# Projection by blocks of 512 tokens, with weights loaded again for every block and the convolution read from PSUM

## The chip, the cores and the metric

The program runs on the eight cores of one Trainium2 chip, the same program on each. The metric is the time on the device in microseconds of the slowest core. Each core has a matrix engine (TensorE, PE in the profile), a vector engine (VectorE, DVE), a scalar engine (ScalarE, ACT), GpSimd (POOL), and a sequencer that issues most of the DMAs (SyncE, SP). Each engine works through its own instructions in order and waits on semaphores.

## What is computed

One block of a streaming encoder for 2048 tokens of width 1024 in float32. The change touches the first lines of it: the norm, the projection to 27 chunks of 128 columns, and the short convolution with SiLU on 12 of them.

```python
def rms_norm(x, g):
    y = xf * lax.rsqrt(jnp.mean(jnp.square(xf), axis=-1, keepdims=True) + EPS)
    return (y * g.astype(jnp.float32)).astype(x.dtype)
...
        h = rms_norm(x, norm_mix_g[l])
        proj = h @ w_in[l]
        (qa, ka, va, qi, ki, wi, qb, kb, vb, zb, bb, ab) = jnp.split(proj, SPLIT_POINTS, axis=-1)
...
    qkv = jax.nn.silu(causal_depthwise_conv(jnp.concatenate([q, k, v], axis=-1), conv_w))
...
        x = x + jnp.concatenate([o_a, o_b], axis=-1) @ w_out[l]
        h = rms_norm(x, norm_ffn_g[l])
        x = x + jnp.square(jax.nn.relu(h @ w_ff1[l])) @ w_ff2[l]
    return rms_norm(x, norm_final_g)
```

Each core computes the output of 256 tokens (its own ones, the last of its window), and for that the keys, values and convolved channels of all 2048 tokens.

## The kernel before

The program has three stages with a barrier between them: `norm_and_projection`, `deltanet_and_selection`, `attention_and_mlp`. Only the first is changed. It writes `projT` in DRAM, chunk by chunk, and the second stage reads it.

Precision comes from splitting: a float32 value is rounded to a high part (ScalarE, a Copy to a type that TensorE takes), and the low part is the value less the high part. A chain of matmuls adds high times high, high times low and low times high over eight pieces of 128 rows (lines 314, 315, 316): 24 matmuls in one PSUM bank.

*Tokens.* x comes in eight blocks of 256 tokens (`x_load`, SP, 1 MB each). For each block: ScalarE squares it (line 219), DVE folds the eight pieces into one (180, 181), TensorE sums over partitions with a matmul by ones (296), ScalarE takes the root by logarithm and exponential (240, 243), DVE multiplies by gain and root (189), ScalarE rounds the high part (229), and GpSimd subtracts for the low part (166). High and low parts of all 2048 tokens stay in SBUF (`xh`, `xl`).

*Weights.* Each of the 27 chunks is loaded once (`w_load`, 512 KB), in a ring of three buffers. ScalarE makes the high part (`split_hi`, 225), GpSimd the low part (`split_lo`, 160). The third buffer lies in memory that the tokens use first.

*Chains.* Eleven chunks are wanted for all tokens (four chains of 512 tokens each), sixteen for the core's own tokens only (one chain of 260: 256 and four before them for the convolution): 44 long and 16 short chains. The first two chunks go block by block while the tokens are prepared; after them one chunk after the other, two short ones between the long ones. Two halves of four PSUM banks alternate between chunks.

*Behind the chains.* ScalarE copies each bank to `stage` (279). For a convolution chunk DVE computes four taps over all 2048 columns at once (203 and three times 205), ScalarE applies SiLU (256), and ScalarE's queue stores 1 MB. The other chunks are stored from `stage`.

## Time and profile before

| | us |
|---|---|
| median of 3 runs | 1190.95 |
| lowest and highest | 1190.2, 1190.96 |
| the profiled execution | 1192.69 |
| its span on the slowest core (3) | 1190.6 |
| spans of the eight cores | 1176.7 to 1190.6 |

Busy shares over the span, by the page: TensorE 78%, DVE 60%, ScalarE 48%, GpSimd 39%. HBM read 106.83 MB and written 25.20 MB.

A row by stretches gives the stretch and its length in us, then the busy time and number of instructions of PE, PEld (weight loads of TensorE), DVE, ACT and POOL, then PEclk, the DMA engines' busy share and GB/s. A timeline row gives start and duration in us, engine, line, operation and count. A row of instruction groups gives line, engine, operation, names (out<-in), shape and count, then busy time and the mean of one in ns, then the idle time of its engine before them and what ended it. L314 is line 314 of the kernel before. The granted clock of TensorE (PEclk) is a share of its full 2.4 GHz; 0.50 is 1.2 GHz.

### The profile page before, as it was taken

What the parts mean: (1) busy time and instruction counts of PE and PEld (TensorE: products, weight loads), DVE (VectorE), ACT (ScalarE), POOL (GpSimd) and SP (SyncE); (2) the same over time, 40 slices, a digit from 0 to 9 for tenths busy, and PEclk for the clock granted to TensorE, in tenths of its full rate; (3) what the DMA queues carried; (4) which work ended last, traced back from release to release, by engine and by line L of the source; (5) the groups of instructions that cost most, each with busy time, mean ns of one, the idle gap of its engine ahead of it and who ended that gap; (6) DMA issues with size and microseconds to landing.
All of it is one profiled execution on the core that took longest, in us unless ns stands there. A gap on an engine that the chain in (4) does not pass through costs nothing. (4 is left out here: it accounts for less than half of the span.)

```text
span 1190.6 us, 16351 instructions; the slowest of 8 cores (1176.7 to 1190.6 us)
## 1 busy us (share of the span) xinstructions
PE 929.7 (78%) x5861; PEld 808.1 (68%) x5861; DVE 715.2 (60%) x1145; ACT 571.4 (48%) x953; POOL 464.3 (39%) x617
## 2 busy tenths in 40 slices
PE   0368989999994236887776677774789898999997
PEld 0257878888884214766666577673567688999996
DVE  3873245433330456676999987786788735555543
ACT  3443132322221225566788888722576645445443
POOL 1544112223220348656688866511010033444440
PEclk9979999999997558998899999987899998999999
DMA  5232422333313982224687442200400053555551
GB/s 141 71 106 104 138 93 62 111 113 108 114 63 99 210 229 57 57 68 96 152 230 185 117 113 58 60 21 17 196 18 1 1 163 121 195 178 178 185 190 50
DMA packets 119167, 133.10 MB, mean 112 GB/s; under 512 B 31808, under 2 KB 98848, under 8 KB 116640
## 3 DMA queue, kind: packets, MB, share of 16 engines
q1 hardware_dynamic: 115200, 118.42, 35.0%
q10 hardware_dynamic: 3888, 13.63, 2.9%
q8 instruction: 48, 0.79, 0.3%
q14 instruction: 31, 0.25, 0.1%
HBM read 106.83 MB, written 25.20 MB: 111 GB/s over the span
## 5 line engine op out<-in xcount | busy, mean ns | idle before, releaser
L1333 POOL TENSOR_TENSOR m_wl<-m_raw,m_wh 128x1024 fp32r<-128x1024 f32 x38 | 91.7, 2414 | 247.3 <-ACT m_wh L1490 247.3
L314 PE MATMUL ps<-xh,wh 128*128 128x512 f32 (+1 forms) x480 | 177.7, 370 | 7.7 <-POOL wl L160 5.2
L315 PE MATMUL ps<-xl,wh 128*128 128x512 f32 (+1 forms) x480 | 175.7, 366 | 0.0
L316 PE MATMUL ps<-xh,wl 128*128 128x512 f32 (+1 forms) x480 | 175.5, 366 | 0.0
L160 POOL TENSOR_TENSOR wl<-wraw,wh 128x1024 fp32r<-128x1024 f32 x18 | 49.6, 2755 | 187.2 <-ACT wh L225 187.2
L314 PEld LDWEIGHTS ps<-xh,wh 128*128 128x128 f32 x480 | 92.1, 192 | 23.3 <-POOL wl L160 5.8
L203 DVE TENSOR_SCALAR work<-stage,cw 128x2048 f32<-128x2048 f32 (+1 forms) x12 | 15.3, 1271 | 150.4 <-ACT stage L279 141.4
L315 PEld LDWEIGHTS ps<-xl,wh 128*128 128x128 f32 x480 | 91.9, 191 | 14.5
L316 PEld LDWEIGHTS ps<-xh,wl 128*128 128x128 f32 x480 | 91.7, 191 | 14.5
L1430 PE MATMUL m_ps<-m_ah,m_wh 128*128 128x256 f32 x320 | 93.9, 293 | 3.8 <-DVE m_al L1669 2.9
L1431 PE MATMUL m_ps<-m_al,m_wh 128*128 128x256 f32 x320 | 91.7, 287 | 0.0
L1432 PE MATMUL m_ps<-m_ah,m_wl 128*128 128x256 f32 x320 | 91.7, 287 | 0.0
L1490 ACT ACTIVATE m_wh<-m_raw 128x1024 fp32r<-128x1024 f32 x72 | 75.8, 1053 | 33.0 <-DMA m_raw<-w_units 32.7
L279 ACT ACTIVATE stage<-ps 128x512 f32<-128x512 f32 (+1 forms) x60 | 31.4, 539 | 119.5 <-PE ps L316 113.6
L728 POOL TENSOR_TENSOR g_sol<-g_sol,g_prod 32x14 f32<-32x14 f32 (+6 forms) x224 | 75.4, 337 | 17.6
L205 DVE SCALAR_TENSOR_TENSOR work<-stage,cw,work 128x2048 f32<-128x2048 f32 (+1 forms) x36 | 78.3, 2175 | 1.3
L726 POOL TENSOR_TENSOR g_prod<-g_sys,g_sol 32x14 f32<-32x14 f32 (+6 forms) x224 | 71.9, 321 | 17.5
L1430 PE MATMUL m_ps<-m_th,m_wh 128*128 128x256 f32 x256 | 72.5, 283 | 1.1 <-DVE m_tl L1676 1.1
L1116 DVE TENSOR_SCALAR_CACHE_REDUCE g_junk<-g_vals,g_trial 128x2048 int8<-128x2048 f32 x31 | 72.5, 2338 | 0.1
L1431 PE MATMUL m_ps<-m_tl,m_wh 128*128 128x256 f32 x256 | 72.4, 283 | 0.0
L1432 PE MATMUL m_ps<-m_th,m_wl 128*128 128x256 f32 x256 | 72.4, 283 | 0.0
L1430 PEld LDWEIGHTS m_ps<-m_ah,m_wh 128*128 128x128 f32 x320 | 62.4, 195 | 5.7 <-issue 2.9
(248 smaller groups left out, 2446.6 us busy)
## 6 DMA issues: line engine op xcount, KB each, us to landing
m_raw<-w_units SPq DMA_DIRECT2D x72, 512.0 KB, 4.1
wraw<-w_proj SPq DMA_DIRECT2D x18, 512.0 KB, 3.7
work<-xT SPq DMA_DIRECT2D x8, 1024.0 KB, 8.1
projT<-work ACTq DMA_DIRECT2D x8, 1024.0 KB, 4.1
g_kv<-projT SPq DMA_DIRECT2D x32, 256.0 KB, 5.4
g_rot<-projT SPq DMA_DIRECT2D x41, 128.0 KB, 6.3
g_rot<-projT SPq DMA_DIRECT2D x20, 256.0 KB, 6.2
work<-w_proj SPq DMA_DIRECT2D x9, 512.0 KB, 4.0
```

Of the source, the lines that this page charges most:

```text
L205: ins = nc.vector.scalar_tensor_tensor(out=conv_acc[:, n % 2, 0:w], in0=stage[:, u, first + j:first + j + w], scalar=cw[:, k, j:j + 1], in ...
L314: nc.tensor.matmul(acc, high[:, kc, :], part(xh, kc), start=(kc == 0), stop=False)
L315: nc.tensor.matmul(acc, high[:, kc, :], part(xl, kc), start=False, stop=False)
L316: last = nc.tensor.matmul(acc, low[:, kc, :], part(xh, kc), start=False, stop=(kc == KC - 1))
L726: st.do(nc.gpsimd.tensor_tensor(part, n[:, j + 1:, j:j + 1].to_broadcast(shape), sol[:, j:j + 1, 0:j].to_broadcast(shape), ALU.mult))
L728: ins = nc.gpsimd.tensor_tensor(sol[:, j + 1:, 0:j], sol[:, j + 1:, 0:j], part, ALU.subtract)
L1116: pick.do(nc.vector.tensor_scalar(low, s, own(trial).bitcast(fp32), None, ALU.is_ge, ALU.add, accum_out=own(count)))
L1333: engine.tensor_tensor(wl[:, n % RING, :], raw[:, n % RAW, :], wh[:, n % RING, :].bitcast(fp32), ALU.subtract).then_inc(done, 1)
L1430: nc.tensor.matmul(dst, hi, x_hi, start=first, stop=False)
L1431: nc.tensor.matmul(dst, hi, x_lo, start=False, stop=False)
L1432: return nc.tensor.matmul(dst, lo, x_hi, start=False, stop=last)
L1490: nc.scalar.activation(wh[:, n % RING, :], raw[:, n % RAW, :], ACT.Copy).then_inc(w_hi, 1)
```

## The change

The function is written anew. What it does:

- **Blocks.** Tokens go in blocks of 512 (`TokenPlan`). The stage walks over eight blocks: first all four (last block of tokens first) for the chunks without convolution that all tokens need, then all four again for the eight long convolution chunks; the core's own chunks go with the last block of tokens, five with its first turn and twelve with its second (the first unit of the list is a long one, C_SMALL). A unit is one chain: 7 units for block 0, 3 each for blocks 1 to 3, 8 each for blocks 4 to 6, 20 for block 7, 60 in all.
- **Tokens** are loaded twice, in four groups of 512 KB per block. Their high and low parts live in a ring of 12 pieces of 128x512. In the first turn they are split *before* the root is known: x times gain is split, and DVE multiplies the projected outputs by the root when it empties the bank. In the second turn ScalarE copies the known root of the block into a PSUM bank (`spread_root`), and DVE scales x by gain and root before the split.
- **Weights** are loaded and split again for every block of the second turn: 54 loads in place of 27. Low parts are made by GpSimd, by DVE for the first two and for every third from number 31 on (`by_pool`). Low parts of x are GpSimd's, except for block 0 (DVE).
- **Convolution.** ScalarE makes the tap of the last weight from PSUM (`first_tap`) and keeps the last three columns for the next block (`tails`). DVE adds three taps straight from PSUM and three small ones of 1, 2 and 3 columns from the tails. Five PSUM banks take the chains in turn.
- **Queues.** All stores move from ScalarE's queue to SP's, each 256 KB or 128 KB. Constants and zero fills stand at step 20.

```diff
+        for kind in indexer + own_first + keys_values:
+            self.units.append((len(self.loads), 0, NB - 1, kind in own_first))
...
+        for i in range(1, NB):
+            self.units += [(again + k, i, self.blocks[i], False) for k in range(3)]
+        for i in range(NB, 2 * NB):
+            long = conv(B_HEADS) + conv(2 * B_HEADS)
+            short = own_last if i == 2 * NB - 1 else []
...
+    def splits_at(self, s):
+
+        return [n for n, first in enumerate(self.first_use) if max(first - 2, 0) == s]
...
+            out += [(i, g) for g, at in enumerate((end - 1, end - 1, end, end)) if at == s]
...
-    XB = 256
...
+    XR, WR, RAW, SR, CR, BANKS = 12, 4, 3, 4, 3, 5
...
-        W_RING = 3
...
+        by_pool = lambda n: n % 3 != 2 if n >= 31 else n >= 2
...
+            def w_load(n):
+                if n >= RAW:
+                    wait_low(sp, n - RAW)
+                sp.dma_start(w_raw[:, n % RAW], w_proj[plan.loads[n][1]]).then_inc(w_in[n % RAW], 16)
...
+            for s in range(N):
+                for i, g in plan.groups_at(s):
+                    if i:
+                        x_low(pool, i, g)
+                for n in plan.splits_at(s):
+                    if by_pool(n):
+                        split_low(pool, n)
...
+                    if i < NB:
+                        nc.vector.tensor_scalar(rows, rows, gm[:, k:k + 1], None, ALU.mult).then_inc(scaled, 1)
+                    else:
+                        nc.vector.scalar_tensor_tensor(out=rows, in0=rows, scalar=gm[:, k:k + 1], in1=spread, op0=ALU.mult,
+                                                       op1=ALU.mult).then_inc(scaled, 1)
...
+                for back in range(1, CONV):
+                    skip = 0 if halo else back
                     ins = nc.vector.scalar_tensor_tensor(
-                        out=conv_acc[:, n % 2, 0:w], in0=stage[:, u, first + j:first + j + w], scalar=cw[:, k, j:j + 1],
-                        in1=conv_acc[:, n % 2, 0:w], op0=ALU.mult, op1=ALU.add)
...
+                        out=out[:, skip:w], in0=acc[:, halo + skip - back:halo + w - back],
+                        scalar=cw[:, k, CONV - 1 - back:CONV - back], in1=out[:, skip:w], op0=ALU.mult, op1=ALU.add)
...
+                tail = tails[:, b % 2, k]
+                for back in range(1, CONV):
+                    ins = nc.vector.scalar_tensor_tensor(out=out[:, 0:back], in0=tail[:, CONV - 1 - back:CONV - 1],
+                                                         scalar=cw[:, k, CONV - 1 - back:CONV - back], in1=out[:, 0:back],
+                                                         op0=ALU.mult, op1=ALU.add)
...
+            for s in range(N + 3):
+                if s - 1 in plan.conv_at:
+                    first_tap(s - 1)
+                if s - 1 in plan.by_act_at:
+                    evacuate(s - 1)
+                if s - 2 in plan.conv_at:
+                    silu(s - 2)
```

What stands on DVE from its first instruction (start of the stage), before (`work` is x and its squares, `stage` the normed block):

```order
L180 TENSOR_TENSOR work<-work 128x1024
L180 TENSOR_TENSOR work<-work 128x512
L181 TENSOR_TENSOR work<-work 128x256
L189 SCALAR_TENSOR_TENSOR stage<-work,gm,rstd 128x256 x8
L180 TENSOR_TENSOR work<-work 128x1024
```

and after, from its second (`x_raw` is a group of x, `sq_sum` and `sq` its squares, `xl` and `wl` the low parts of x and of a weight):

```order
L168 TENSOR_TENSOR xl<-x_raw,xh 128x1024
L259 TENSOR_SCALAR x_raw<-x_raw,gm 128x512 x2
L269 TENSOR_TENSOR sq_sum<-sq_sum,sq 128x1024
L168 TENSOR_TENSOR xl<-x_raw,xh 128x1024
L259 TENSOR_SCALAR x_raw<-x_raw,gm 128x512 x2
L269 TENSOR_TENSOR sq_sum<-sq_sum,sq 128x1024
L168 TENSOR_TENSOR xl<-x_raw,xh 128x1024
L259 TENSOR_SCALAR x_raw<-x_raw,gm 128x512 x2
L269 TENSOR_TENSOR sq_sum<-sq_sum,sq 128x1024
L272 TENSOR_TENSOR sq_sum<-sq_sum 128x512
L168 TENSOR_TENSOR xl<-x_raw,xh 128x1024
L156 TENSOR_TENSOR wl<-w_raw,wh 128x1024 x2
```

The root no longer stands between the x load and the split; the low parts of block 0 and of the first two weights come to DVE, and all four groups stand ahead of the first weight's low part.

What stands on DVE for convolution chunks before, late in the stage (2048 columns for a long chunk, 256 for one of the core's own; DVE has nothing else there):

```order
L203 TENSOR_SCALAR work<-stage,cw 128x2048
L205 SCALAR_TENSOR_TENSOR work<-stage,cw,work 128x2048 x3
L203 TENSOR_SCALAR work<-stage,cw 128x256
L205 SCALAR_TENSOR_TENSOR work<-stage,cw,work 128x256 x3
L203 TENSOR_SCALAR work<-stage,cw 128x256
L205 SCALAR_TENSOR_TENSOR work<-stage,cw,work 128x256 x3
```

and after, at the end of block 4, where the scaling of block 5 stands between the taps:

```order
L304 SCALAR_TENSOR_TENSOR conv_out<-tails,cw,conv_out 128x1
L304 SCALAR_TENSOR_TENSOR conv_out<-tails,cw,conv_out 128x2
L304 SCALAR_TENSOR_TENSOR conv_out<-tails,cw,conv_out 128x3
L261 SCALAR_TENSOR_TENSOR x_raw<-x_raw,gm,ps 128x512 x4
L290 SCALAR_TENSOR_TENSOR conv_out<-ps,cw,conv_out 128x511
L290 SCALAR_TENSOR_TENSOR conv_out<-ps,cw,conv_out 128x510
L290 SCALAR_TENSOR_TENSOR conv_out<-ps,cw,conv_out 128x509
L304 SCALAR_TENSOR_TENSOR conv_out<-tails,cw,conv_out 128x1
L304 SCALAR_TENSOR_TENSOR conv_out<-tails,cw,conv_out 128x2
L304 SCALAR_TENSOR_TENSOR conv_out<-tails,cw,conv_out 128x3
L261 SCALAR_TENSOR_TENSOR x_raw<-x_raw,gm,ps 128x512 x4
L290 SCALAR_TENSOR_TENSOR conv_out<-ps,cw,conv_out 128x511
```

One unit's convolution is now six operations on 512 columns or fewer, and four scalings of x stand ahead of the taps at each of a block's last two units.

What stands on GpSimd before, from its first working instruction (the eight in a row are the low parts of x):

```order
L160 TENSOR_TENSOR wl<-wraw,wh 128x1024 x2
L166 TENSOR_TENSOR xl<-stage,xh 128x8x256 x8
L160 TENSOR_TENSOR wl<-work,wh 128x1024
L160 TENSOR_TENSOR wl<-wraw,wh 128x1024 x2
L160 TENSOR_TENSOR wl<-work,wh 128x1024
```

and after, from the same place to the first units of block 4:

```order
L156 TENSOR_TENSOR wl<-w_raw,wh 128x1024 x5
L168 TENSOR_TENSOR xl<-x_raw,xh 128x1024 x2
L156 TENSOR_TENSOR wl<-w_raw,wh 128x1024
L168 TENSOR_TENSOR xl<-x_raw,xh 128x1024 x2
L156 TENSOR_TENSOR wl<-w_raw,wh 128x1024 x2
L168 TENSOR_TENSOR xl<-x_raw,xh 128x1024 x10
L156 TENSOR_TENSOR wl<-w_raw,wh 128x1024
L168 TENSOR_TENSOR xl<-x_raw,xh 128x1024 x2
L156 TENSOR_TENSOR wl<-w_raw,wh 128x1024 x7
L168 TENSOR_TENSOR xl<-x_raw,xh 128x1024 x2
```

Low parts of x now come in pairs between those of weights, through the whole stage.

## Rows read from the trace of the kernel before

**Rows 1.** Median span and mean granted clock of each die.
```profile
die 0 (median of its cores): 1183.9 us, clock 0.927
die 1 (median of its cores): 1182.9 us, clock 0.925
```

**Rows 2.** Busy time by stretches of core 3.
```profile
0.00:51.00 51.00, 3.88 (x7) 1.76 (x8) 29.01 (x36) 18.91 (x16) 17.34 (x13) 1.00 0.39 105
51.00:107.00 56.00, 42.60 (x155) 33.15 (x156) 38.47 (x52) 21.51 (x19) 27.35 (x6) 0.88 0.25 73
107.00:160.00 53.00, 53.00 (x234) 43.87 (x235) 10.35 (x4) 12.44 (x19) 9.73 (x4) 1.00 0.40 136
107.00:367.40 260.40, 255.13 (x1296) 218.01 (x1296) 93.39 (x48) 73.73 (x98) 64.76 (x25) 0.99 0.31 108
370.00:1190.60 820.60, 628.06 (x4405) 555.20 (x4405) 554.37 (x1009) 456.86 (x820) 354.82 (x574) 0.91 0.41 116
```

**Rows 3.** Timeline of ScalarE at the stage's end: start, duration, what, idle before.
```profile
334.13 0.60 ACT L279 ACTIVATE stage<-ps 128x512 f32<-128x512 f32 x1 [4.84 <-PE ps L316]
...
367.38 0.39 ACT L279 ACTIVATE stage<-ps 128x260 f32<-128x260 f32 x1 [2.46 <-PE ps L316]
...
370.04 1.28 ACT L913 ACT_TABLE_LOAD   x1 [2.27 <-PEq L80]
```

**Rows 4.** Instruction groups by shape, whole span: the first of three matmul lines.
```profile
L314 PE MATMUL ps<-xh,wh 128*128 128x512 f32 x352 | 141.7, 403 | 7.7 <-POOL wl L160 5.2 <-POOL xl L166 2.6
...
L314 PE MATMUL ps<-xh,wh 128*128 128x260 f32 x128 | 36.0, 281 | 0.0
```

**Rows 5.** Busy time in a short stretch near the start.
```profile
8.00:10.00 2.00, 0.00 (x0) 0.00 (x0) 0.00 (x0) 0.00 (x0) 0.00 (x0) 1.00 0.98 210
```

**Rows 6.** DVE groups by shape, then two lines (duration ns min/median/max).
```profile
L203 DVE TENSOR_SCALAR work<-stage,cw 128x2048 f32<-128x2048 f32 x8 | 10.3, 1286 | 141.4 <-ACT stage L279 141.4
L180 DVE TENSOR_TENSOR work<-work 128x1024 f32<-128x1024 f32 x8 | 9.8, 1220 | 15.0 <-ACT work L219 15.0
...
L1230 DVE SCALAR_TENSOR_TENSOR g_relu<-g_ps,g_gg,g_aq 128x512 f32<-128x512 f32 x2 | 1.5, 750 | 2.3 <-ACT g_relu L1046 2.3
...
L1212 DVE TENSOR_TENSOR g_Z<-g_Z,g_ps x16: 680/688/689, 478.0 to 805.1; 128x512 f32<-128x512 f32 x16
...
L1118 DVE SCALAR_TENSOR_TENSOR g_trial<-g_drop,g_trial x31: 159/160/2265, 574.5 to 777.1; 128x1 int32<-128x1 int32 x31
```

**Rows 7.** ScalarE and GpSimd groups by shape, whole span.
```profile
L1333 POOL TENSOR_TENSOR m_wl<-m_raw,m_wh 128x1024 fp32r<-128x1024 f32 x38 | 91.7, 2414 | 247.3 <-ACT m_wh L1490 247.3
...
L225 ACT ACTIVATE wh<-wraw 128x1024 fp32r<-128x1024 f32 x18 | 19.1, 1059 | 8.4 <-ACT work L256 6.1 <-ACT stage L279 1.2 <-issue 1.1
```

**Rows 8.** Timeline of TensorE in its first chain, which starts at 51.41 us.
```profile
54.33 0.63 PE L314 MATMUL ps<-xh,wh 128*128 128x512 f32 x1
54.76 0.51 PE L315 MATMUL ps<-xl,wh 128*128 128x512 f32 x1
```

**Rows 9.** Timeline of ScalarE, DVE and GpSimd early in the stage.
```profile
12.51 1.91 ACT L219 ACTIVATE work<-work 128x2048 f32<-128x2048 f32 x1 [10.49 <-DMA work<-xT]
...
22.07 3.80 POOL L160 TENSOR_TENSOR wl<-wraw,wh 128x1024 fp32r<-128x1024 f32 x1 [20.60 <-ACT wh L225]
22.45 3.97 DVE L180 TENSOR_TENSOR work<-work 128x1024 f32<-128x1024 f32 x2
...
35.73 9.59 POOL L166 TENSOR_TENSOR xl<-stage,xh 128x2048 fp32r<-128x2048 f32 x2
36.35 4.60 DVE L181 TENSOR_TENSOR work<-work 128x256 f32<-128x256 f32 x1
```

**Rows 10.** DMAs to the end of the stage: total; issues, KB each, us to landing.
```profile
DMA packets 19231, 37.80 MB, mean 102 GB/s; under 512 B 1424, under 2 KB 14352, under 8 KB 17808
...
wraw<-w_proj SPq DMA_DIRECT2D x18, 512.0 KB, 3.7
work<-xT SPq DMA_DIRECT2D x8, 1024.0 KB, 8.1
```

More of the change, by code:

```diff
@@ L66, in norm_and_projection @@
-    kinds = every[:2]
-    for n, kind in enumerate(every[2:]):
-        kinds += [kind] + (own[2 * n - 2:2 * n] if n else [])
-    assert len(own) == 2 * len(every[3:])
-    N = len(kinds)
-    conv_order = [c for c, kind in enumerate(kinds) if kind[0] == "conv"]
-    conv_at = {c: n for n, c in enumerate(conv_order)}
-    spans = lambda c: NB if kinds[c][3] == "all" else 1
-    chains = [(c, tb) for tb in range(NB) for c in range(2)] + [(c, tb) for c in range(2, N) for tb in range(spans(c))]
@@ L75, in norm_and_projection @@
-    chain_at = {x: n for n, x in enumerate(chains)}
-    evac_at = {x: n for n, x in enumerate((c, tb) for c in range(N) for tb in range(spans(c)))}
-    last_of = lambda c: spans(c) - 1
-    bank_user = lambda c, tb: next((x, tb) for x in range(c - 2, -1, -2) if tb < spans(x))
-    ss_bank = lambda b: 2 * NB - 2 + b % 2
+    N, NX, NB = len(plan.units), len(plan.blocks), plan.NB
+    XR, WR, RAW, SR, CR, BANKS = 12, 4, 3, 4, 3, 5
     with ExitStack() as ctx:
@@ new lines, in _ @@
+            x_load(0, 0)
+            w_load(0)
+            sp.dma_start(gm[:, :], a["g_mix"]).then_inc(gains_in, 16)
+            for g in range(1, 4):
+                x_load(0, g)
+            w_load(1)
+            w_load(2)
+            sp.dma_start(cw[:, :, :], a["conv_w"]).then_inc(const_in, 16)
+            n = RAW
+            for s in range(N + 3):
+                while n < len(plan.loads) and plan.first_use[n] - 4 <= s:
+                    w_load(n)
+                    n += 1
+                for i in range(1, NX):
+                    if s == plan.x_first[i - 1]:
+                        for g in range(4):
+                            x_load(i, g)
+                if s == 20:
+                    for name in "ident triu strict upper_far off16".split():
+                        sp.dma_start(early[name][:, :], a[name]).then_inc(early_in, 16)
@@ L196, in _ @@
[L196 to L204 removed]
+            dve.wait_ge(gains_in, 16)
@@ new lines, in _ @@
+            for s in range(N + 2):
+                if s - 1 in plan.by_dve_at:
+                    evacuate(s - 1)
+                for i, g in plan.groups_at(s):
+                    scale(i, g)
+                    if i < NB:
+                        add_squares(i, g)
+                    if i == 0:
+                        x_low(dve, i, g)
+                if s - 1 in plan.conv_at:
+                    taps(s - 1)
+                for n in plan.splits_at(s):
+                    if not by_pool(n):
+                        split_low(dve, n)
@@ new lines, in project @@
+            def project(u):
+                n, i, b, is_own = plan.units[u]
+                wait_low(pe, n)
+                if u >= BANKS:
+                    bank_free(u - BANKS)
+                w = width(u)
+                acc, high, low = acc_of(u), wh[:, n % WR], wl[:, n % WR]
+                for k in range(KC):
+                    if u == plan.x_first[i] and k % 2 == 0:
+                        wait_x_low(pe, i, k // 2)
+                    part = lambda x: x[:, x_slot(i, k), 512 - w:512]
+                    nc.tensor.matmul(acc, high[:, k, :], part(xh), start=(k == 0), stop=False)
+                    nc.tensor.matmul(acc, high[:, k, :], part(xl), start=False, stop=False)
+                    last = nc.tensor.matmul(acc, low[:, k, :], part(xh), start=False, stop=(k == KC - 1))
+                    if u == plan.x_last[i] and k < XR - KC:
+                        last.then_inc(x_free, 1)
```

444 lines of the change are left out of this document (255 added, 189 removed).

## The prediction

> **What bounds the kernel now.** I read the spans of the cores first [rows 1]: the two dies agree within 1 us, and the slowest core, core 3, spans 1190.6 us; the execution it belongs to took 1192.7 us, 1.7 us above the median of the runs shown (1190.95 us). The sum below is made on core 3 and against that execution, and its difference is then laid on the median. The changed function is the first stage of the program and ends in a barrier: ScalarE's table load of the next stage starts at 370.0 us [rows 3]. So the question is only when that barrier comes. What follows (820 us [rows 2]) is the same code on the same data, and I cost it at nothing.
>
> In the table by stretches [rows 2] the reader is to see three regimes. Up to 51 us TensorE has done nothing but sums of squares. From 51 to 107 us it is busy 42.6 of 56 us at a granted clock of 0.88. From 107 to 367 us it is busy all but 5.3 us. The matmul groups [rows 4] say how much work that is: 44 chains of 24 matmuls 512 wide and 16 chains of 24 matmuls 260 wide. ScalarE empties each chain as it ends, so its copy and the idle time ahead of it give the pace of a chain [rows 3]: 4.84 + 0.60 = 5.44 us for a long chain, 2.46 + 0.39 = 2.85 us for a short one. Work on TensorE: 44 x 5.44 + 16 x 2.85 = 285.0 us. The last chain ends at 367.4 us, so **82.4 us are lost**, nearly all at the start: each 256-token block walks x load, squares, sum, root, scaling, high part, low part before the next moves on, and the projection has to wait for four of them. This 82.4 us is all that the change can win, and TensorE's work does not change (the same 60 chains, the same widths).
>
> **The change, part by part.**
> *Start.* The first matmul no longer waits for the root (it multiplies the outputs instead), only for high and low parts of gain times x. The first loads: with several outstanding, 1 MB of x landed so that ScalarE began at 12.5 us [rows 9], with transfers at 210 GB/s [rows 5]. Half the size first puts the first group at about 8.5 us and the four groups at 2.5 us intervals (0.52 MB / 210 GB/s) to 16.5 us. DVE is the longest queue behind them: per group two gains at 0.48 us (a quarter of the 1.29 us at 2048 wide, plus the 0.16 us that the smallest operation takes [rows 6]), one addition of squares at 1.22 us, one low part at 1.22 us [rows 6]; four groups and a ScalarE step of 1.06 us [rows 7] in the first end at about 26.0 us, and the low part of weight 0 stands behind them all: 27.3 us, first matmul 27.5. TensorE comes from idle, and its first matmuls run 0.42 us apart [rows 8] in place of 5.44 / 24 = 0.23, as before from 51.41 to 54.76 us (1.2 GHz of 2.4): 8 matmuls, plus 1.6 us; the sum of squares behind the first unit costs about 1.1 us. The seven units of block 0 (3 long, 4 short, 27.7 us) end at 58.0 us. **Loss so far 30.2 us.** Weights 3 to 6 come 4 us after the buffer is free and don't hold it up.
>
> *Blocks 1 to 3 before the convolution* (three units, 16.3 us each). Their preparation is a ring: root of block i, two squares, gain, high and low parts of block i+1, the last of which TensorE needs at three quarters of its first chain. Root two ScalarE steps of 0.7 us (a 512-wide bank copy takes 0.60 [rows 3]), squares and high parts 1.06 each, low parts on GpSimd 2.4 us each [rows 7]. Here two engines share something: in [rows 9] GpSimd's 2.4 us operation takes 3.80 when DVE's 128x1024 addition runs inside it, and a DVE addition of 0.42 us takes 4.60 while GpSimd works on a 4.7 us one. So DVE's operations with both inputs in SBUF, and its gain multiplications, exclude GpSimd's. Per block DVE has 8 x 0.48 + 3 x 1.22 + 0.69 = 8.2 us of those and GpSimd 4 x 2.44 = 9.8: 18.0 us, more than the 16.3 of TensorE. Walking the ring gives 19.4 us per block, and 21.0 for the first, which also has three weights to split: **loss 4.7 + 3.1 + 3.1 = 10.9 us.** Bounds: 0 (nothing collides) and 6 us more (each block at 21.3 us, its 2.9 MB at the 136 GB/s of the busiest stretch of [rows 2]). I take the ring's value.
>
> *Blocks 4 to 6* (eight convolution units each, 43.5 us). DVE: three taps from PSUM at 0.75 us, which GpSimd does not disturb: the addition with one input in PSUM took 680 to 689 ns in all its 16 instances [rows 6], in stages where GpSimd was busy 355 of 820 us [rows 2]. Three small head taps on 1 to 3 columns at 0.16 us each plus the wait for one GpSimd operation, about 2.1 us at most (159 to 2265 ns for a 128x1 operation of that kind [rows 6]). Scaling 8 x 0.75 / 8. In all 2.25 + 0.5 + 0.3 (gaps) + 0.75 = 3.8 us undisturbed, 5.0 to 5.4 with the wait, of 5.44: it just fits (I take 5.0, because after one wait GpSimd is idle until ScalarE feeds it), and five PSUM banks cover a lag. GpSimd: a weight 2.5 and half a low part 1.2, 3.7 us. ScalarE: tap and SiLU 0.6 each [rows 3], weight 1.06, share of x 0.6, in all 3.2 us. SP: a weight of 512 KB must land within 11 us of its issue; rows say 3.7 [rows 10]. The head of a block is where it is late: DVE does four scalings ahead of the taps in two steps running (3.0 us each), so ScalarE's high parts and GpSimd's queue of two low parts and a weight end 1 to 2 us after TensorE wants them. I get 2.8 us at block 4 and 2.5 at each of the next three: **loss 10.3 us** (0 if the banks hide it, 20 if each costs 5).
>
> *Block 7* (8 long, 12 short, 20 weights). A unit lasts 3.9 us on average and needs a weight each: 134 GB/s and stores on top, against 210 seen [rows 5]. The three raw buffers allow 6.5 us from issue to landing; weights took 3.7 in the median [rows 10]. **Loss 5 us**, between 0 and 15.
>
> *End.* Now: 367.38 us to 370.04 is 2.7 us [rows 3]. After: the last but one unit needs three taps of 0.48 and a SiLU of 0.4 (as the 260-wide copy), then two stores in a row from SP: **3.3 us.**
>
> Traffic rises by 27 weights of 0.52 MB and a second x of 8.4 MB: the stage moves 37.8 MB now, 102 GB/s [rows 10], and would move 60.3 MB, 175 GB/s.
>
> *A rule beside the rows.* The Trainium skill ("SBUF — State Buffer", section "Who interferes with whom") says that DVE and GpSimd take one port pair as an exclusive lock, that a DVE operation with two SBUF inputs blocks for the whole GpSimd instruction, and that one with at most one SBUF input does not. [rows 9] and [rows 6] agree for both kinds. By that rule every head tap may be blocked, and the result is that of rival C below; by the 160 ns median of [rows 6] alone they would cost 0.5 us a unit and nothing on the path.
>
> **Sum.** 285.0 + 30.2 + 10.9 + 10.3 + 5.0 = 341.4 us for TensorE's end, 344.7 for the barrier, against 370.0: 25.3 us less. 1192.7 - 25.3 = 1167.4 us for the profiled execution, 1.7 less for the median: **1166 us**.
>
> **Rivals.**
> (A) *The overlap is as good as drawn*: no collisions, banks hide the heads of blocks. Only the start (30.2) and sums of squares (3 x 1.1) are lost: 318.5 + 3.3 = 321.8, 48 us less: 1143 us. For it: waits on GpSimd in the dense stretch were 5.2 us in total [rows 4]. Against it: the 18.0 us of exclusive work in a 16.3 us block.
> (B) *Streaming is late.* Three raw buffers are too few where units are short: were landing 8.5 us, each three weights of block 7 would be 2 us late, 13 us in all, and blocks 1 to 3 run at 21.3 us (+6 us): 25.3 - 19 = 6 us less, 1185 us. For it: 8.1 us for 1 MB of x [rows 10]. Against: those are twice as large.
> (C) *DVE becomes the bound by its head taps*, and the kernel is slower. GpSimd has 1.5 operations per unit, 3.7 us; if DVE waits for all of them, a long unit takes 3.8 + 3.7 = 7.5 us on DVE against 5.44, on 32 units 66 us: 1232 us at the worst. It decides from 5.44 + 25.3 / 32 = 6.2 us per unit. I put this rival at 6.6 us, where DVE waits for three quarters of GpSimd's time: 32 x (6.6 - 5.44) = 37 us, 1166 + 37 = 1203 us. For it: 2265 ns for a 128x1 operation. Against: its median is 160, and after one wait the next small operations follow at once while GpSimd has yet to be fed by ScalarE.
>
> **Chances.** Forecast (1153 to 1179) 0.48; A 0.15; B 0.19; C 0.14; the losses of blocks 1 to 7 (26.2 us) doubled, which is an even result, 0.04. Range 1143 to 1192: it takes in A, B and the bounds above (1166 + 6 + 10 + 10), and leaves out C and the far ends. A measurement can tell about 0.2% (2.4 us) from no change: faster by more 0.80, within 0.04, slower 0.16.
>
> **What the profile after would show.** First projection matmul at 27 to 28 us (later: DVE's queue or loads); block 0 done near 58; 19 to 20 us between the sums of squares of blocks 1 to 3, with TensorE waiting for GpSimd's low part of x; in blocks 4 to 6 stalls only at block heads; head taps (128x1 to 128x3) mostly 0.16 us with one long one per unit; barrier near 345 us. The prediction is wrong if TensorE waits inside blocks 4 to 6 (C), if ScalarE waits for landings of weights (B), or if the span after the barrier differs from 820 us.

## The result: the changed kernel is slower

The changed kernel took 1219.22 us in the median against 1190.95 us of the kernel before, a ratio of 1.0235 with a 95% interval of 1.0193 to 1.0278. The prediction had been 1166 us, with a range of 1143 to 1192 us: it forecast a gain of 25 us where the kernel lost 28. The profiled execution took 1222.13 us. In some executions the cores of one die show a lower granted clock and take longer; the ratios leave these out, the medians do not.

The first thing to read is where the time went: into the changed stage or into what follows it. The first fence is the span of each core of the changed kernel, the second its busy time by stretches of the slowest core (core 1): ahead of the first projection matmul, block 0, blocks 1 to 3, blocks 4 to 6, block 7, and all after the next stage's table load.

```profile
core 0: 1194.2 us, clock 0.920
core 1: 1220.3 us, clock 0.909
core 2: 1194.3 us, clock 0.923
...
die 0 (median of its cores): 1200.8 us, clock 0.920
die 1 (median of its cores): 1211.9 us, clock 0.918
```

```profile
0.00:25.20 25.20, 0.00 (x0) 0.00 (x1) 13.37 (x18) 12.47 (x12) 2.13 (x9) 1.00 0.51 147
25.20:59.00 33.80, 31.26 (x171) 26.60 (x171) 14.39 (x15) 13.16 (x14) 19.84 (x9) 1.00 0.70 210
59.00:128.70 69.70, 60.44 (x223) 44.96 (x223) 42.64 (x47) 30.16 (x33) 40.47 (x16) 0.90 0.45 132
128.70:302.00 173.30, 146.66 (x576) 113.07 (x576) 121.02 (x153) 63.53 (x104) 82.76 (x35) 0.93 0.50 154
302.00:388.00 86.00, 83.15 (x480) 72.96 (x480) 52.86 (x84) 38.74 (x64) 33.53 (x14) 0.96 0.53 155
392.20:1220.30 828.10, 637.11 (x4405) 562.34 (x4405) 554.73 (x1009) 456.17 (x820) 354.29 (x574) 0.89 0.43 115
```

The table load starts at 392.2 us, 22.2 us later than in [rows 3], in place of 25.3 us earlier. After it come 828.1 us against 820.6 in [rows 2], but that is a matter of which core is looked at: over the 8 cores, the table load comes at 365.2 us before and 389.2 after, and what follows takes 818.3 and 818.7 us. So **the stage lost 24 us and the rest nothing** in the mean of the cores. The slowest core lost more, 29.7 us (1190.6 to 1220.3), because the cores lie further apart: it is 12.5 us above their mean now and was 7.1 above it before. The loss is easy to see in the fourth line above: 24 long chains of blocks 4 to 6 are 24 x 5.44 = 130.6 us of work and took 173.3 us, at a granted clock of 0.93. The kernel before had TensorE busy 255 of 260 us once it was under way [rows 2].

What TensorE waited for stands in the waits of the changed kernel up to 400 us (total us, times, longest):

```profile
ACT tails L368 <- DMA projT<-conv_out: 61.8, 16, 11.2
...
ACT conv_out L383 <- DVE conv_out L304: 39.2, 17, 4.6
...
PE ps L460 <- DVE wl L156: 25.2, 1, 25.2
PE ps L460 <- POOL wl L156: 25.2, 12, 6.3
...
PE ps L460 <- POOL xl L168: 15.8, 12, 3.1
```

TensorE waits for GpSimd's low part of a weight: the first 25.2 us are the start, and the other 25.2 us are 12 waits inside the blocks, one of them 6.3 us long. GpSimd in its turn waits for ScalarE's high part. And ScalarE has a wait that my prediction does not contain at all: 61.8 us in 16 waits at line 368, its first instruction of a unit, **for the landing of a DMA, the store of an earlier convolution**. The timelines of one such place, block 5, which began at 184.58 us (start, duration, instruction, idle before), ScalarE first, then the DMA issues of SP, TensorE, and GpSimd:

```profile
195.20 1.04 ACT L358 ACTIVATE wh<-w_raw 128x1024 fp32r<-128x1024 f32 x1
206.14 0.17 ACT L368 ACTIVATE tails<-ps 128x3 f32<-128x3 f32 x1 [9.90 <-DMA projT<-conv_out]
...
207.30 1.05 ACT L358 ACTIVATE wh<-w_raw 128x1024 fp32r<-128x1024 f32 x1
```

```profile
184.93 0.44 SPq L190 DMA_DIRECT2D projT<-conv_out  x1
194.38 0.33 SPq L182 DMA_DIRECT2D w_raw<-w_proj  x1
194.75 2.95 SPq L177 DMA_DIRECT2D x_raw<-xT  x4
197.75 0.62 SPq L190 DMA_DIRECT2D projT<-conv_out  x1
```

```profile
210.83 0.80 PE L460 MATMUL ps<-xh,wh 128*128 128x512 f32 x1 [4.96 <-POOL wl L156]
```

```profile
187.28 4.73 POOL L168 TENSOR_TENSOR xl<-x_raw,xh 128x1024 fp32r<-128x1024 f32 x2 [2.76 <-ACT xh L352]
191.98 2.37 POOL L156 TENSOR_TENSOR wl<-w_raw,wh 128x1024 fp32r<-128x1024 f32 x1
...
208.43 2.34 POOL L156 TENSOR_TENSOR wl<-w_raw,wh 128x1024 fp32r<-128x1024 f32 x1 [9.72 <-ACT wh L358]
```

The buffers of the convolutions' results form a ring of three. ScalarE's first tap of a convolution writes the buffer from which the third convolution before it is stored, so it waits until that store has landed. The store stands in SP's queue behind the weight load of the same step, which waits for GpSimd's low part of an earlier weight (194.38, right behind GpSimd's instruction of 191.98), and at the head of a block also behind the four loads of the next x, 2 MB (194.75). It was issued at 197.75 us and ScalarE went on at 206.14. In those 9.90 us ScalarE makes no high part, so GpSimd idles, and TensorE stands still for 4.96 us when its prepared weights are used up. Then its first matmul takes 0.80 us in place of 0.40 [rows 4]: the granted clock from 210.8 to 216.2 us is 0.50, the lower of its two levels (1.2 GHz of 2.4). From the start of its first matmul to that of its 24th this unit took 7.99 us against 5.37 in the next one. A stall of 5 us cost 7.6.

### The profile page after: what moved, and what is told of

The parts are those of the page before. It is cut to its first block and busy times, and to the rows that moved or that the text cites. A ratio compares the mean times of both kernels' runs of the same rounds, so it can differ in the third digit from the quotient of the medians.

```text
span 1220.3 us, 16851 instructions; the slowest of 8 cores (1194.2 to 1220.3 us)
## 1 busy us (share of the span) xinstructions
PE 958.6 (79%) x5853; PEld 819.9 (67%) x5853; DVE 799.0 (65%) x1323; ACT 615.0 (50%) x1048; POOL 533.1 (44%) x654
## 5 line engine op out<-in xcount | busy, mean ns | idle before, releaser
L460 PE MATMUL ps<-xh,wh 128*128 128x512 f32 (+1 forms) x480 | 187.7, 391 | 66.5 <-DVE wl L156 25.2
L461 PE MATMUL ps<-xl,wh 128*128 128x512 f32 (+1 forms) x480 | 181.9, 379 | 0.0
L462 PE MATMUL ps<-xh,wl 128*128 128x512 f32 (+1 forms) x480 | 181.6, 378 | 0.0
L156 POOL TENSOR_TENSOR wl<-w_raw,wh 128x1024 fp32r<-128x1024 f32 x44 | 106.0, 2418 | 146.0 <-ACT wh L358 146.0
L290 DVE SCALAR_TENSOR_TENSOR conv_out<-ps,cw,conv_out 128x511 f32<-128x511 f32 (+3 forms) x108 | 77.6, 719 | 72.7 <-ACT conv_out L369 70.2
L461 PEld LDWEIGHTS ps<-xl,wh 128*128 128x128 f32 x480 | 94.9, 198 | 17.2 <-issue 1.5
L462 PEld LDWEIGHTS ps<-xh,wl 128*128 128x128 f32 x480 | 94.6, 197 | 17.2
L168 POOL TENSOR_TENSOR xl<-x_raw,xh 128x1024 fp32r<-128x1024 f32 x28 | 72.3, 2602 | 52.7 <-ACT xh L352 52.7
L872 POOL TENSOR_TENSOR g_sol<-g_sol,g_prod 32x14 f32<-32x14 f32 (+6 forms) x224 | 72.2, 323 | 17.5
L304 DVE SCALAR_TENSOR_TENSOR conv_out<-tails,cw,conv_out 128x1 f32<-128x1 f32 (+2 forms) x96 | 71.1, 740 | 3.4
```

Source lines behind the costliest of these rows:

```text
L156: engine.tensor_tensor(wl[:, n % WR], w_raw[:, n % RAW], wh[:, n % WR].bitcast(fp32), ALU.subtract).then_inc(done, 1)
L290: ins = nc.vector.scalar_tensor_tensor(out=out[:, skip:w], in0=acc[:, halo + skip - back:halo + w - back], scalar=cw[:, k, CONV - 1 - back ...
L460: nc.tensor.matmul(acc, high[:, k, :], part(xh), start=(k == 0), stop=False)
L461: nc.tensor.matmul(acc, high[:, k, :], part(xl), start=False, stop=False)
L462: last = nc.tensor.matmul(acc, low[:, k, :], part(xh), start=False, stop=(k == KC - 1))
```

## The experiments

All times named "table load" are the start of the next stage's table load, mean of the 8 cores of the profiled execution. Blocks are counted from the first matmul of one to that of the next (block 7 to the end of its last), means over the cores too (us). The time is the median, and the ratio is to executions of the kernel before made beside each kernel, whose medians were 1190.95 to 1198.17 us: times of two rows are therefore compared by their ratios.

| kernel | block 0 | 1, 2, 3 | 4, 5, 6 | 7 | table load | after it | time, ratio to before |
|---|---|---|---|---|---|---|---|
| before | | | | | 365.2 | 818.3 | 1190.95 |
| changed | 34.2 | 23.3, 21.9, 22.9 | 54.0, 59.3, 58.8 | 85.8 | 389.2 | 818.7 | 1219.22, 1.0235 |
| ring of 6 | 33.9 | 23.1, 22.3, 22.8 | 47.9, 50.8, 50.8 | 83.5 | 364.4 | 819.7 | 1202.03, 1.0027 |
| store first | 34.3 | 23.2, 22.3, 23.0 | 50.8, 53.2, 50.8 | 83.3 | 369.7 | 816.6 | 1202.22, 1.0049 |
| both | 34.3 | 23.4, 22.2, 22.8 | 47.6, 49.9, 50.2 | 83.7 | 363.3 | 820.8 | 1198.70, 1.0014 |
| ring, no head taps | 33.9 | 23.1, 22.1, 23.0 | 48.1, 47.9, 47.5 | 81.1 | 355.8 | 817.5 | 1191.37 (the profiled execution) |
| ring, fused gain | 31.9 | 23.5, 17.7, 18.5 | 47.1, 49.7, 49.9 | 83.4 | 352.8 | 824.0 | 1186.21, 0.9933 |
| ring, spread x | 35.8 | 18.1, 22.1, 22.8 | 49.1, 49.9, 48.9 | 80.9 | 356.9 | 817.8 | 1196.62, 0.9983 |
| ring, fused, spread | 31.6 | 20.1, 17.7, 18.5 | 48.9, 50.0, 49.8 | 83.0 | 350.3 | 820.4 | 1185.76, 0.9898 |
| ring, tails in PSUM | 34.5 | 23.2, 22.1, 22.8 | 47.0, 47.0, 47.0 | 81.1 | 355.1 | 822.3 | 1189.29, 0.9942 |
| all four | 31.8 | 20.6, 17.7, 18.5 | 46.6, 44.8, 44.8 | 79.5 | 335.2 | 820.4 | 1172.38, 0.9786 |

What follows the table load varies by some us from run to run and core to core without a pattern, which is why the mechanisms are judged by the table load and the kernels by their ratio.

Some of these means hold something that is not the edit's. In the executions of ring of 6, store first, and ring without head taps (and of the kernel with moved buffers below), cores 6 and 7 had a granted clock of only 0.81 from 130 to 260 us, and with ring, fused and spread cores 4 and 5 had 0.81 from 260 to 345 us. Cores 0 and 6 with the ring of 6:

```profile
130.00:260.00 130.00, 123.32 (x503) 96.72 (x502) 108.53 (x137) 55.74 (x90) 73.06 (x31) 0.96 0.63 193
...
130.00:260.00 130.00, 126.14 (x475) 102.70 (x474) 105.11 (x130) 53.94 (x89) 69.86 (x30) 0.81 0.60 182
```

Over the other six cores the table load comes at 362.1 us with the ring of 6, 369.1 with store first, 353.1 without head taps and 348.3 with ring, fused and spread. Where it matters, both figures are given below.

**The ring of stores.** The landing theory says that the wait ends either with more buffers or with the store earlier in SP's queue. Three kernels: six buffers in place of three,

```
-    XR, WR, RAW, SR, CR, BANKS = 12, 4, 3, 4, 3, 5
+    XR, WR, RAW, SR, CR, BANKS = 12, 4, 3, 4, 6, 5
```

> The ring of convolution outputs grows from 3 to 6 buffers, nothing else. Theory S (stores): in the changed kernel ScalarE's first tap waits for the landing of the store three convolutions earlier (16 waits, 61.8 us on core 1), and that store is queued on SP behind x loads and behind a weight load that itself waits for GpSimd. Then blocks 4 to 6 (58 us each on core 1, 44.8 us at the pace of the chains) fall to 48 to 51 us each, the wait vanishes, and the stage ends 20 to 30 us earlier. Theory L (lock): the head taps with both inputs in SBUF wait for GpSimd and make DVE late (2.0 to 2.4 us per unit, 4.9 us at block heads); then only the wait's name changes and the stage gains under 8 us.

three buffers, but the store of a step ahead of its loads,

```
             for s in range(N + 3):
+                if 0 <= s - 3 < N:
+                    store(s - 3)
                 while n < len(plan.loads) and plan.first_use[n] - 4 <= s:
...
-                if 0 <= s - 3 < N:
-                    store(s - 3)
```

> On SP each step issues its store ahead of the weight load and the x loads of that step; three buffers. Theory S: the store no longer stands behind the x loads (8.3 us to land behind 2 MB) nor behind the weight load's wait for GpSimd, so the waits of the first tap fall from 61.8 us to under 25 and the stage ends 10 to 25 us earlier. If the wait comes from the landing time alone and not from the place in the queue, it gains under 5 us. Theory L: under 5 us.

and both edits together.

> Six buffers and the store ahead of the loads in each step of SP. If both only removed one wait (the first tap for a landed store), this is within 2 us of the ring of 6 alone (barrier at 364 us, mean of cores). If the late weight loads behind the stores also count, blocks 4 to 6 gain 1 to 3 us each, or lose as much because weights now stand behind stores that wait for SiLU.

The ring alone takes the table load from 389.2 to 364.4 us, **24.8 us** (27.1 on the six cores), nearly all in blocks 4 to 6 (172.1 to 149.5 us). ScalarE's first instruction of a unit no longer waits for the landing of a store on this kernel's slowest core (core 6); it now waits for TensorE, as it should:

```profile
ACT tails L368 <- PE ps L462: 67.6, 22, 6.3
...
ACT conv_out L383 <- DVE conv_out L304: 48.6, 21, 4.6
```

The order alone gives 19.5 us (20.1 on the six cores), and both together 1.1 us more than the ring (1.2 less against its six cores): the same wait, reached from two sides. So the mechanism is shown: a wait for a landing on a ring too short, made long by what stands ahead of the store in SP's queue. With the ring the kernel is even with the one before (1.0027, interval 0.9979 to 1.0075), not faster.

**The head taps and GpSimd's lock.** My rival C was that DVE's head taps, with both inputs in SBUF, wait for GpSimd's instructions. To price it I left the head taps out of the ring-of-6 kernel (they compute the first three columns of each 512-token block from the tail of the block before; without them these columns lack those terms):

```
-                tail = tails[:, b % 2, k]
-                for back in range(1, CONV):
-                    ins = nc.vector.scalar_tensor_tensor(out=out[:, 0:back], in0=tail[:, CONV - 1 - back:CONV - 1],
...
```

> On top of the ring of 6, the three head taps of each long convolution unit are left out, so the first three columns of each block lack them. It prices everything that the head taps cost, their waits for GpSimd included. Theory L (DVE's head taps behind GpSimd are what is left): blocks 4 to 6 fall from 49.8 us each (mean of cores) to 46 or less, the barrier from 364 to 352 or less. Against it: if block heads are late because of GpSimd's own queue (two low parts of x and one of a weight), they stay within 1.5 us of 49.8.

The table load came 8.6 us earlier (355.8, or 353.1 against 362.1 on the six cores), short of the 352 that I had expected: on the six cores each of blocks 4 to 6 still takes 47 us, 2.2 more than its eight chains. A later run has the head taps back, but with the tails in two PSUM banks that are free from block 4 on, so that each has one operand in PSUM:

```
+        tails = ps[:, 5:7, 0:3 * B_HEADS * (CONV - 1)].rearrange("p u (k j) -> p u k j", k=3 * B_HEADS)
...
+                elif u in plan.long_at and plan.long_at[u] % (2 * B_HEADS) == 0:
+                    act.wait_ge(conv_done, n)
```

> The changed kernel with six convolution buffers, and the block tails kept in two free PSUM banks (5 and 6, free once the sums of squares are done) instead of SBUF, so that each head tap has one operand in PSUM and one in SBUF, as the three long taps have; ScalarE's first tail copy of each block waits for the head taps of the unit before. Theory (head taps with two SBUF operands wait for GpSimd's instructions, those with a PSUM operand don't): the head taps take about 0.3 us each, also beside GpSimd, three of them 0.9 us instead of up to 4.9; the table load comes near the 355.8 us of the kernel that left the head taps out, 355 to 359 us, instead of 364.4, and the time is 1191 to 1196 us. Rival (what holds the head taps is their place behind other work or their tiny shape, not GpSimd): they keep 0.5 to 1.4 us each and the table load stays at 362 to 366 us.

DVE's groups by shape from 130 to 345 us (count, then busy us and mean ns), ring of 6 first, then with the tails in PSUM; the long taps stand beside them:

```profile
L304 DVE SCALAR_TENSOR_TENSOR conv_out<-tails,cw,conv_out 128x1 f32<-128x1 f32 x30 | 43.7, 1458 | 1.1
L290 DVE SCALAR_TENSOR_TENSOR conv_out<-ps,cw,conv_out 128x510 f32<-128x510 f32 x30 | 22.5, 749 | 1.1
...
L304 DVE SCALAR_TENSOR_TENSOR conv_out<-tails,cw,conv_out 128x2 f32<-128x2 f32 x30 | 17.0, 568 | 1.1
...
L304 DVE SCALAR_TENSOR_TENSOR conv_out<-tails,cw,conv_out 128x3 f32<-128x3 f32 x30 | 11.0, 367 | 1.1
```

```profile
L292 DVE SCALAR_TENSOR_TENSOR conv_out<-ps,cw,conv_out 128x510 f32<-128x510 f32 x31 | 23.2, 749 | 1.1
...
L308 DVE SCALAR_TENSOR_TENSOR conv_out<-ps,cw,conv_out 128x3 f32<-128x3 f32 x31 | 6.8, 221 | 1.1
L308 DVE SCALAR_TENSOR_TENSOR conv_out<-ps,cw,conv_out 128x2 f32<-128x2 f32 x31 | 6.8, 219 | 1.1
L308 DVE SCALAR_TENSOR_TENSOR conv_out<-ps,cw,conv_out 128x1 f32<-128x1 f32 x31 | 6.8, 219 | 1.1
```

The same three operations on the same few columns take 1458, 568 and 367 ns with the tail in SBUF and 219 to 221 ns with it in PSUM, beside the same GpSimd work; the long taps take 749 ns in both. The table load came at 355.1 us, as without head taps: **the lock cost 9 us**, and all of it goes. Blocks 4 to 7 together say it without the two cores at 0.81: 231.2 us with the ring of 6, 222.4 without head taps, 222.2 with the tails in PSUM. No run has the tails in PSUM with the ring of three. The time is 1189.29 us, 0.9942 (0.9920 to 0.9964) of the kernel before. By the rule that the Trainium skill gives ("SBUF — State Buffer", section "Who interferes with whom"), a DVE instruction with two SBUF inputs contends with a GpSimd instruction that reads SBUF, and one with at most one, outside the 2-port modes, does not; these rows agree.

Where the lock bites is seen in the kernel with ring, fused gain and spread x. DVE and GpSimd on core 0 in the last unit of block 5, where x for block 6 is prepared (TensorE's next chain began at 211.85 after a wait of 1.63 us):

```profile
204.49 1.40 DVE L268 SCALAR_TENSOR_TENSOR x_raw<-x_raw,gm,ps 128x512 f32<-128x512 f32 x2
205.81 2.31 DVE L298 SCALAR_TENSOR_TENSOR conv_out<-ps,cw,conv_out 128x511 f32<-128x511 f32 x3
208.16 3.91 DVE L312 SCALAR_TENSOR_TENSOR conv_out<-tails,cw,conv_out 128x1 f32<-128x1 f32 x3
211.99 1.40 DVE L268 SCALAR_TENSOR_TENSOR x_raw<-x_raw,gm,ps 128x512 f32<-128x512 f32 x2
```

```profile
207.07 2.41 POOL L175 TENSOR_TENSOR xl<-x_raw,xh 128x1024 fp32r<-128x1024 f32 x1 [2.77 <-ACT xh L366]
209.44 2.36 POOL L157 TENSOR_TENSOR wl<-w_raw,wh 128x1024 fp32r<-128x1024 f32 x1
```

From the first gain to the next, 204.49 to 211.99, it is 7.50 us: gains 1.40, long taps 2.31, head taps 3.91, held until GpSimd's two instructions (2.41 and 2.36 us) are through. That is above TensorE's pace of 5.6 us; where DVE has no gains and GpSimd one instruction, it is under it. So the lock decides at the heads of blocks and hides elsewhere.

**Blocks 1 to 3.** Here the changed kernel took 69.7 us on core 1, where I had 59.8. DVE and GpSimd at the end of block 2, where x for block 3 is prepared, and after them DVE at the start of the program:

```profile
104.68 1.21 DVE L269 TENSOR_TENSOR sq_sum<-sq_sum,sq 128x1024 f32<-128x1024 f32 x1
105.81 3.00 DVE L259 TENSOR_SCALAR x_raw<-x_raw,gm 128x512 f32<-128x512 f32 x2
```

```profile
105.93 2.60 POOL L168 TENSOR_TENSOR xl<-x_raw,xh 128x1024 fp32r<-128x1024 f32 x1 [1.46 <-ACT xh L352]
109.99 2.88 POOL L168 TENSOR_TENSOR xl<-x_raw,xh 128x1024 fp32r<-128x1024 f32 x1 [1.46 <-ACT xh L352]
```

```profile
13.71 0.88 DVE L259 TENSOR_SCALAR x_raw<-x_raw,gm 128x512 f32<-128x512 f32 x2
```

Two gain multiplications take 3.00 us beside a GpSimd instruction and 0.88 us at the start, where GpSimd has none. The gain reads one tensor from SBUF, not two, and is held all the same, so counting inputs is not enough to tell which operation is held. In an otherwise unchanged ring-of-6 kernel, I had ScalarE apply the gain as it writes the high part and DVE make the low part in one operation, so that neither GpSimd nor a gain multiplication stands in the preparation of x in blocks 0 to 3:

```
+                    last = nc.scalar.activation(xh[:, at + k], x_raw[:, g, k], ACT.Copy, scale=gm[:, 2 * g + k:2 * g + k + 1])
...
+                    last = nc.vector.scalar_tensor_tensor(out=xl[:, at + k], in0=x_raw[:, g, k], scalar=gm[:, 2 * g + k:2 * g + k + 1],
+                                                          in1=xh[:, at + k].bitcast(fp32), op0=ALU.mult, op1=ALU.subtract)
```

> On top of the ring of 6, in the first turn ScalarE applies the gain while it rounds, and DVE makes the low part of x in one operation (x times gain less high), so that GpSimd touches no x there and DVE has no gain multiplication. My theory is that blocks 1 to 3 (23.1, 22.3, 22.8 us against 16.8 of TensorE) are bound by a ring in which DVE's gains and GpSimd's low parts exclude each other: they fall to 17 to 19 us each, the barrier comes 10 to 15 us earlier. Rival: they are bound by the landing of x (the four groups are asked for one by one as the last block's low parts end); then they stay above 21 us.

Blocks 2 and 3 fell from 22.3 and 22.8 us to 17.7 and 18.5 (three chains of 5.6 are 16.8), block 0 by 2.0 (after a first matmul 1.2 us later), block 1 not at all; the table load came 11.6 us earlier (9.3 against the six cores), and the kernel was 0.7% faster than the one before: 0.9933 (0.9904 to 0.9962). The landing of x, the rival, would have kept these blocks above 21 us. But the edit takes away the collision and GpSimd's own 2.4 us for each low part at once, and what each of them cost is not shown.

**Spreading the preparation of x.** The x groups of a block are prepared two and two in the last two units of the block before. With 16 in place of 12 column blocks of x in SBUF they can be one in each of four units:

```
-            out += [(i, g) for g, at in enumerate((end - 1, end - 1, end, end)) if at == s]
+            early = i == 1 or i > self.NB
+            out += [(i, g) for g, at in enumerate((end - 3, end - 2, end - 1, end) if early else (end - 1, end - 1, end, end)) if at == s]
```

> The changed kernel with six convolution buffers (as the run with the ring of six) and 16 instead of 12 column blocks of x in SBUF, so that the four x groups of block 1 and of blocks 5 to 7 are prepared one in each of the last four units of the block before, instead of two and two in its last two. Theory: what is left of the loss in blocks 4 to 6 with the ring of six (47.9, 50.8 and 50.8 us, mean of 8 cores, against 8 chains of 5.60 us = 44.8) is the bunching of gain, high part and low part of x behind one another on VectorE, ScalarE and GpSimd in the last two units, with the head taps caught behind the two GpSimd low parts. Spread over four units, blocks 5 and 6 take 45.5 to 47 us and the table load comes at 352 to 357 us instead of 364.4; the time is 1190 to 1195 us beside 1202 of the ring of six. Rival: the loss is that of the head taps against every GpSimd operation, wherever it stands; then moving the groups only moves it, blocks 5 and 6 stay at 50 to 51 us and the table load stays at 362 to 366 us.

> Both: the fused gain of blocks 0 to 3 (ScalarE applies the gain as it writes the high part, VectorE makes the low part in one operation, GpSimd does none of it) and the x groups spread over four units, with six convolution buffers. Theory: the parts add. The fused kernel had its table load at 352.8 us with 23.5, 17.7, 18.5 us in blocks 1 to 3 and 49.7, 49.9 in blocks 5 and 6; spreading takes 3 to 4 us off each of blocks 5, 6 and the head of 7, and up to 5 off block 1, so the table load comes at 335 to 343 us and the time is 1168 to 1178 us, ratio to before 0.980 to 0.988. Rival (every GpSimd operation costs the head taps, wherever it stands): table load 350 to 353 us and about 1186 us, as the fused kernel.

The first kernel's table load came at 356.9 us, the edge of the 352 to 357 expected, but by other blocks than I had said: block 1 gained 5.0 us and block 7 2.6, while block 0 lost 1.9 and block 4 1.2, and blocks 5 and 6, where I had expected 4 to 5 us each, gained only 0.9 and 1.9. I had expected 335 to 343 us for the second kernel. It came at 350.3 (348.3 on six cores) with 1185.76 us, which are the rival's numbers, 350 to 353 and about 1186: block 1 gained 3.4 us and blocks 5 and 6 nothing. Each unit with an x group still has two GpSimd instructions to wait for, as the rows above show; the wait was only moved.

**All four together.** If that reading is right, freeing the head taps must now give more than the 9.3 us that it gave alone, as four units per block are bound by them.

> All four together: six convolution buffers, fused gain in blocks 0 to 3, x groups spread over four units, tails in PSUM. Theory: in the kernel with the first three, the unit with an x group took 7.49 us because VectorE's round was gain 1.40, long taps 2.31 and head taps 3.91 us; with head taps of 0.9 us the round is 4.6 us, under TensorE's 5.60 us, so blocks 5 and 6 take 44.8 to 46 us instead of 50.0 and 49.8, and block 4 and the head of block 7 lose 2 to 4 us each less. Table load 333 to 338 us instead of 350.3, time 1168 to 1174 us, ratio to before 0.978 to 0.985. Rival: TensorE is then held by something else at the same place (the low parts of weights behind those of x on GpSimd, 2 x 2.4 us per unit), blocks 5 and 6 stay above 48 us and the table load above 345 us.

The table load came at 335.2 us, 15.1 us earlier (13.1 against the six cores), where the tails in PSUM alone had given 9.3 (7.1); blocks 5 and 6 take 44.8 us each, 8 x 5.60, so TensorE does not wait there at all. The stretches of its slowest core (core 6), blocks 4 to 6 and block 7:

```profile
115.00:251.00 136.00, 134.38 (x574) 107.57 (x574) 85.04 (x165) 66.94 (x109) 87.96 (x38) 1.00 0.65 196
251.00:331.00 80.00, 80.00 (x484) 71.10 (x483) 41.10 (x73) 35.58 (x60) 29.70 (x13) 1.00 0.62 165
```

The kernel took 1172.38 us, a ratio of 0.9786 (0.9764 to 0.9809) to the one before: 2.1% faster than it and, by the ratios (0.9786 / 1.0235), 4.4% less than the change as it was made. The four gains apart (24.8, 11.6, 7.5, 9.3) sum to 53.2 us and together give 54.0, as if they simply added; on the cores that kept their clock they are 27.1, 9.3, 5.2 and 7.1, in sum 48.7 us, so together they give 5 us more than apart.

**The pace of a chain.** All kernels of the new form run a long chain in 5.60 us, those of before in 5.44 [rows 3]. No other engine and no DMA is needed for that: with VectorE, ScalarE and GpSimd all idle the matmuls start 0.233 us apart on core 1 of the changed kernel (122 pairs) and 0.227 on core 3 of the kernel before (350 pairs), and with no DMA under way the changed kernel has 0.233 as well (200 pairs). In the last kernel ScalarE's first instruction of each unit shows it:

```profile
212.78 0.16 ACT L391 ACTIVATE ps<-ps 128x3 f32<-128x3 f32 x1 [3.38 <-PE ps L486]
...
218.38 0.16 ACT L391 ACTIVATE ps<-ps 128x3 f32<-128x3 f32 x1 [3.38 <-PE ps L486]
...
223.98 0.16 ACT L391 ACTIVATE ps<-ps 128x3 f32<-128x3 f32 x1 [3.38 <-PE ps L486]
```

I moved all buffers by 32 bytes in SBUF, in the ring-of-6 kernel.

```
+        sb("pad", [P, 8])
```

> On top of the ring of 6, all buffers of the stage lie 32 bytes further on. A long chain paces 5.60 us in every kernel of the new form on every core, and 5.44 us before, with the same 24 matmuls. If the place of the operands in SBUF sets it, the pace changes with 32 bytes (before, the token buffer began at 32 modulo 64 bytes, now at 0); if not, it stays 5.60.

The pace stayed at 5.60 us, the table load at 364.8 us and the time at 1205.18 us (one execution). That excludes this one placement and nothing more; the cause stays open.

## Why the prediction was wrong, step by step

On core 1 the barrier came at 392.2 us where I had 344.7. The 47.5 us between them, by my own terms:

*TensorE's work, 285.0 us.* The chains run at 5.60 and 2.88 us in place of 5.44 and 2.85: 44 x 0.16 + 16 x 0.03 = 7.5 us. A pace read from the kernel before was carried over as if it were a constant. It is contained in the differences below.

*Start, block 0 done at 58.0 us.* Measured 59.0, by two misses that cancel. The first matmul came at 25.2 where I had 27.5, and block 0 then took 33.8 us where I had 30.5: 0.6 of that is the pace, and 1.6 and 0.9 are waits for GpSimd's low parts of weights. The first of them was late because ScalarE had waited 6.3 and 0.9 us for the landings of two weights, of which I had written that they "don't hold it up":

```profile
43.09 1.06 ACT L358 ACTIVATE wh<-w_raw 128x1024 fp32r<-128x1024 f32 x1 [6.30 <-DMA w_raw<-w_proj]
...
46.65 0.50 PE L460 MATMUL ps<-xh,wh 128*128 128x512 f32 x1 [1.64 <-POOL wl L156]
```

*Blocks 1 to 3, 59.8 us.* Measured 69.7: **9.9 us**. The mechanism was the one named, gains and additions of DVE against GpSimd's low parts, and the size was off. I took a gain as 0.48 us and added exclusive times up to 18.0 us per block. The rows show that a pair of gains lies between GpSimd's instructions and takes 3.00 us in place of 0.96, on the path of the ring from block to block. TensorE then waits at three quarters of each block's first chain, up to 3.1 us at a time (the last row of the waits above), and comes back at the lower clock: 0.90 granted over these blocks. I had the clock in the term for the start and nowhere else. I had also named the rule on SBUF inputs without its exception for the 2-port modes, but I did count the gains among the operations that are held.

*Blocks 4 to 6, 138.4 us* (130.6 of chains, 2.8 and twice 2.5 at their heads). Measured 173.3: **35 us, and this is the step that failed.** Over the 8 cores the figure is 172.1, 33.7 above mine. 22.6 of these are the ring of stores (172.1 to 149.5; 24.5 on the six cores, 147.6). I listed SP's duty as "a weight of 512 KB must land within 11 us" and "five PSUM banks cover a lag"; the convolution's result buffers, of which there are three, I did not count, nor that the wait for a landing stands in ScalarE's queue, ahead of the high parts that TensorE lives on. I costed this wait at nothing and gave no reason. The kernel before has such a wait already, of ScalarE for the landing of a store, 5.9 us in all:

```profile
L279 ACT ACTIVATE stage<-ps 128x512 f32<-128x512 f32 x44 | 25.3, 598 | 108.3 <-PE ps L316 102.4 <-DMA projT<-stage 5.9
```

8.5 us are the head taps (149.5 to 141.0; 6.6 on the six cores). With the ring of 6 the three took 2.4 us a unit in the mean (1458, 568 and 367 ns), where my 5.0 us allows 1.7. I took DVE's unit at 5.0 us "because after one wait GpSimd is idle until ScalarE feeds it": true in the middle of a block, wrong at its head, where three GpSimd instructions follow one another (187.28 to 194.35 above). The last 2.6 are less than the changed pace, 24 x 0.16 = 3.8; so my 2.5 to 2.8 us for the head of a block stands, once the two waits are gone.

*Block 7 and the end.* 86.0 us on core 1 against my 85.3, and 4.2 against 3.3. That the sum is near is luck. With all four edits the block takes 79.5 us, and its chains alone are 79.4 (8 x 5.60 and 12 x 2.88), so the landings of weights, for which I had 5.0, cost nothing that shows there. In their place stand the stores (2.3 us, 85.8 to 83.5 in the means), the head taps (2.4, to 81.1), the pace (1.6) and some 1.7 at the head, for which I had 2.5.

*What follows the barrier.* Costed at nothing; the means are 818.3 and 818.7 us. Right.

*The rivals.* C (1203 us, 0.14) had the right sign, but that is no merit of its mechanism, which is real and worth 9 us, not 37: it was not what made the kernel slower. B was about landings too, but of weights and x; a weight landed in 4.9 us in the median, and the landing that mattered was the store's. The case that decided was not among my rivals, and with 0.80 on faster I was far too sure: both sides of the forecast rested on the same list of waits, and a wait missing from the list was missing from the bounds.

## What to carry to other kernels

When a change makes one engine wait for a buffer, count every ring on that engine's path, the result buffers of the stores too: the depth must cover the landing and all that the issuing queue has ahead of the store, here a wait for GpSimd, a weight and 2 MB of x. Where GpSimd is busy, keep one operand of DVE's operations in PSUM, the small ones too: what they cost is the wait, not the work. And single edits hide one another: the spreading of x gave blocks 5 and 6 0.9 and 1.9 us alone, and 2.2 each once the head taps were free (47.0 to 44.8), so judge an edit by the wait that it ends, and run the combination. Look at the granted clock of every core before taking a mean: two cores at 0.81 made the ring of 6 look 2.3 us poorer, and the edits measured against it 2.3 us better.

## What the runs showed of the hardware that I had not expected

- A stall of TensorE costs more than its length: after 4.96 us without work a unit took 7.99 us from the start of its first matmul to that of its last, against 5.37, and its first matmul 0.80 us against 0.40.
- A chain of 24 matmuls of the same shape takes 5.60 us in one kernel and 5.44 in another, on all cores, at a granted clock of 1.00 in both ([rows 2], and the stretch from 115 us above), other engines and DMAs idle or not. The cause is open.
- A 1-column DVE operation took 1458 ns in the mean beside GpSimd with both inputs in SBUF, and 219 ns with one of them in PSUM.
